# More slab places, a split softmax and earlier row sums in the cross-attention of a hybrid decoder layer

## The diff under test

- The ring can have further regions: `region` adds a tensor whose units may hold slabs of a stated range of positions in the queue. During head 0 the query blocks 8 to 15 of RB, not yet written, give two more places ("wx0", for slabs up to the first query slab that head 1 fills). At head 3 the activations RA, whose last reader is done, give four more ("wx1").
- `softmax` makes maximum, exponentials and sums as before; reciprocal and division are put in a list and are made after the first unit of the next fill, or ahead of the next transposes.
- The norm sums of the first query product are made before its block 11, those of the first FFN product after its block 13, instead of after the product.
- In the last w_xo loop one square is made for every second block, all on ScalarE, with the additions alternating between VectorE and GpSimd; the remaining eight follow after the loop. A fourth buffer for squares lies where the FFN's cached rows are loaded (pcg).

```diff
--- before.py
+++ after.py
@@ -205,6 +205,9 @@
         self.head = 0
         self.live = {}
         self.limit = 1 << 30
+        self.where = {}
+        self.regs = []
+        self.region(ws, 0, 1 << 30)
 
     def add(self, src, *shape):
         self.q.append((src, shape))
@@ -215,20 +218,39 @@
             n *= x
         return n, -(-n // UNIT)
 
+    def region(self, t, lo, hi):
+        self.regs.append((t, 0 if not self.regs else self.regs[-1][2], t.shape[1] // UNIT, lo, hi))
+        t, a, n, lo, hi = self.regs[-1]
+        self.regs[-1] = (t, a, a + n, lo, hi)
+
+    def place(self, i, u):
+        for r, (t, a, b, lo, hi) in enumerate(self.regs):
+            if not lo <= i < hi:
+                continue
+            b = min(b, self.units) if r == 0 else b
+            for x in ([self.head] if r == 0 else []) + list(range(a, b)):
+                if x + u <= b and not any(x < q and p < x + u for (p, q) in self.live.values()):
+                    return r, x
+        return None
+
+    def flat(self, r, at, n):
+        t, a = self.regs[r][0], self.regs[r][1]
+        return t[:, (at - a) * UNIT:(at - a) * UNIT + n]
+
     def pump(self):
         while self.issued < min(len(self.q), self.limit):
             i = self.issued
             n, u = self.need(i)
-            ok = [x for x in [self.head] + list(range(self.units)) if x + u <= self.units
-                  and not any(x < b and a < x + u for (a, b) in self.live.values())]
-            if not ok:
+            ok = self.place(i, u)
+            if ok is None:
                 return
-            at = ok[0]
+            r, at = ok
             src, shape = self.q[i]
-            flat = self.ws[:, at * UNIT:at * UNIT + n]
-            self.S.load('pool', flat, src)
+            self.S.load('pool', self.flat(r, at, n), src)
             self.live[i] = (at, at + u)
-            self.head = at + u
+            self.where[i] = r
+            if r == 0:
+                self.head = at + u
             self.issued += 1
 
     def get(self):
@@ -238,7 +260,7 @@
         n, u = self.need(i)
         at = self.live[i][0]
         shape = self.q[i][1]
-        flat = self.ws[:, at * UNIT:at * UNIT + n]
+        flat = self.flat(self.where[i], at, n)
         names = ['a', 'b', 'c'][:len(shape)]
         if len(shape) == 1:
             return i, flat
@@ -520,6 +542,10 @@
                 cnt['F'] += 1
             n = cnt[o]
             cnt[o] += 1
+            if (h, o, n) == (1, 'q', 0):
+                at_q2 = len(ring.q)
+            if (h, o, n) == (3, 'K', 0):
+                at_h3 = len(ring.q)
             if o == 'K':
                 ring.add(cmk_d[h, n], 16, 256)
             elif o == 'V':
@@ -528,6 +554,7 @@
                 ring.add(w_xq[2 * (h + 1) + n], KC, 256)
             else:
                 ring.add(w_xo[h - 1, n], 4, 1024)
+    at_w3 = len(ring.q)
     for n in range(2):
         ring.add(w_xo[3, n], 4, 1024)
     di = 0
@@ -1113,11 +1140,14 @@
 
     i, w = ring.get()
     i2, w2 = ring.get()
+    ring.region(at("wx0", [128, 4 * UNIT], BF16, RBo + 8 * NT * 2), 0, at_q2)
+    ring.pump()
     p0, p1 = pset_next(), pset_next()
     for k in range(KC):
+        if k == 11:
+            stats([accx], C3, [pc, pd], rstdx, rstdx)
         unit_k(p0, lambda kk: w[:, kk, 0:128], xa, k, k == 0, k == KC - 1)
         unit_k(p1, lambda kk: w[:, kk, 128:256], xa, k, k == 0, k == KC - 1)
-    stats([accx], C3, [pc, pd], rstdx, rstdx)
     STT(t3(RB[:, 0, :]), v3(p0), XSC, t3(rstdx[:, :]), MUL, MUL)
     STT(t3(RB[:, 1, :]), v3(p1), XSC, t3(rstdx[:, :]), MUL, MUL)
     ring.free(i)
@@ -1138,9 +1168,18 @@
         for i in range(m):
             A_(dst[0:n, i * 256:(i + 1) * 256], src[:, i, :], AF.Exp, scale=1.0, bias=stat[0:n, c0 + i:c0 + i + 1],
                accum=stat[0:n, c0 + 2 + i:c0 + 3 + i])
-        RCP(sm, sm)
-        for i in range(m):
-            TS(dst[0:n, i * 256:(i + 1) * 256], dst[0:n, i * 256:(i + 1) * 256], stat[0:n, c0 + 2 + i:c0 + 3 + i], MUL)
+
+        def norm():
+            RCP(sm, sm)
+            for i in range(m):
+                TS(dst[0:n, i * 256:(i + 1) * 256], dst[0:n, i * 256:(i + 1) * 256], stat[0:n, c0 + 2 + i:c0 + 3 + i], MUL)
+        norms.append(norm)
+
+    norms = []
+
+    def flush():
+        while norms:
+            norms.pop(0)()
 
     def wo_unit(w, p, dm, j):
         for ci, (a, b) in enumerate(C3):
@@ -1155,13 +1194,20 @@
                 for ci, (a, b) in enumerate(C3):
                     S.mms([(pa[:, ci, 0:b - a], w[:, k, j * 128:(j + 1) * 128], RA[:, k, a:b], k == 0, k == KC - 1) for k in range(KC)])
                     STT(RB[:, blk, a:b], pa[:, ci, 0:b - a], XSC, rstdx[:, a:b], MUL, MUL)
+                if j == 0:
+                    flush()
         else:
             for j in range(8):
                 wo_unit(w, h - 1, 8 * n + j, j)
+                if j == 0:
+                    flush()
         ring.free(i)
 
     late = []
     for h in range(4):
+        if h == 3:
+            ring.region(at("wx1", [128, 8 * UNIT], BF16, RAo), at_h3 + 1, at_w3)
+            ring.pump()
         for dc in range(4):
             AC(padded(qpad[:, dc, :]), RB[:, 4 * h + dc, 0:64].rearrange("p (g i t) -> p g i t", g=4, i=4))
         AC(qpad[:, :, 544:548], RB[:, 4 * h:4 * h + 4, 64:68])
@@ -1264,10 +1312,20 @@
     Fz, foff = stack(Zo, [("rstdf", [128, NT], F32), ("accf", [128, NT], F32), ("gtl", [128, FC, 34], F32), ("pcg", [128, FC, 32], F32)])
     assert foff <= TOP
     rstdf, accf, gtl, pcg = Fz["rstdf"], Fz["accf"], Fz["gtl"], Fz["pcg"]
-    sqf = [at("sqf%d" % i, [128, NT], F32, o) for i, o in enumerate([Eo, Eo + 4384, OFF["gtl"]])]
+    sqf = [at("sqf%d" % i, [128, NT], F32, o) for i, o in enumerate([Eo, Eo + 4384, OFF["gtl"], OFF["pcg"]])]
     accg = at("accg", [128, NT], F32, Eo + 8768)
     accs = [accf, accg]
-    lag = []
+    sn = [0]
+
+    def square():
+        dm = sn[0]
+        sn[0] += 1
+        if dm < 2:
+            A_(accs[dm][:, :], RH[:, dm, :], AF.Square)
+        else:
+            A_(sqf[dm % 4][:, :], RH[:, dm, :], AF.Square)
+            TT(accs[dm % 2][:, :], accs[dm % 2][:, :], sqf[dm % 4][:, :], ADD, eng='pool' if dm % 2 else 'dve')
+
     for n in range(2):
         i, w = ring.get()
         for j in range(8):
@@ -1276,18 +1334,11 @@
             unit(pset, lambda k: w[:, k, j * 128:(j + 1) * 128], lambda k: RB[:, 12 + k, :], nk=4, order='k' if dm == 0 else 'c')
             TT(t3(RH[:, dm, :]), v3(pset), t3(RH[:, dm, :]), ADD)
             A_(RA[:, dm, :], RH[:, dm, :], AF.Copy, scale=gains[:, GI['ffn'], dm:dm + 1])
-            if dm < 2:
-                A_(accs[dm][:, :], RH[:, dm, :], AF.Square)
-            elif dm % 3 == 2:
-                TT(sqf[0][:, :], RH[:, dm, :], RH[:, dm, :], MUL, eng='pool')
-                TT(accs[0][:, :], accs[0][:, :], sqf[0][:, :], ADD, eng='pool')
-            else:
-                A_(sqf[1 + dm % 3][:, :], RH[:, dm, :], AF.Square)
-                if lag:
-                    TT(accs[1][:, :], accs[1][:, :], lag.pop(0)[:, :], ADD)
-                lag.append(sqf[1 + dm % 3])
+            if dm % 2:
+                square()
         ring.free(i)
-    TT(accs[1][:, :], accs[1][:, :], lag.pop(0)[:, :], ADD)
+    while sn[0] < KC:
+        square()
     S.load('sp', pcg[:, :, :], cffn_d.rearrange("p (j r) -> p j r", j=FC))
     gs = at("gs", [128, NT], F32, Eo)
     cc = at("cc", [128, NT], F32, Eo + 4384)
@@ -1315,7 +1366,8 @@
             for k in range(KC):
                 unit_k(pa, lambda kk: w[:, 0, kk, :], xa, k, k == 0, k == KC - 1)
                 unit_k(pb, lambda kk: w[:, 1, kk, :], xa, k, k == 0, k == KC - 1)
-            stats(accs, C3, [pc, pd], rstdf, rstdf)
+                if k == 13:
+                    stats(accs, C3, [pc, pd], rstdf, rstdf)
             pg, pu = pa, pb
             un[0] = 0
         else:
```

## The computation

```python
def cross_attn(hn, mk, mv, w_q, w_o):
    b, t, _ = hn.shape
    q = (hn @ w_q).reshape(b, t, X_HEADS, X_HD)
    s = jnp.einsum('bthd,bmhd->bhtm', q, mk).astype(jnp.float32) * (X_HD ** -0.5)
    p = jax.nn.softmax(s, axis=-1).astype(mv.dtype)
    o = jnp.einsum('bhtm,bmhd->bthd', p, mv).reshape(b, t, D_MODEL)
    return o @ w_o


def conv_ffn(hn, prev, w_g, w_u, c_w, c_b, w_d):
    gc, new_prev = causal_conv(hn @ w_g, prev, c_w)
    return (jax.nn.silu(gc + c_b) * (hn @ w_u)) @ w_d, new_prev


def layer(x, conv_prev, s0, ffn_prev, mk, mv, nm, w_in, ...):
    m, conv_new, s_new = mixer(rmsnorm(x, nm), ...)
    h = x + m
    h = h + cross_attn(rmsnorm(h, nx), mk, mv, w_xq, w_xo)
    f, ffn_new = conv_ffn(rmsnorm(h, nf), ffn_prev, w_fg, w_fu, fc_w, fc_b, w_fd)
    return h + f, conv_new, s_new, ffn_new
```

## Where the time went without the edit

| | |
|---|---|
| time, median of 3 runs | 2225.39 us (2221.05 to 2344.08) |
| profiled execution, its time | 2222.16 us |
| profiled execution, span of the slowest core | 2221.1 us (cores 2202.6 to 2221.1) |
| TensorE busy | 2015.6 us, 91% of the span |
| VectorE / ScalarE / GpSimd busy | 954.2 / 473.3 / 293.6 us |
| granted TensorE clock, mean by core | 0.959 to 0.966 |
| DMA moved | 233.22 MB, mean 105 GB/s |
| chain that ended last | TensorE 82%, DMA 9%, VectorE 4%, ScalarE 3% |

### Its profile

How to read it: one execution, slowest core, us unless ns; L and a number is a source line. 1 busy time by engine, 2 the same in 40 slices (tenths; PEclk the granted TensorE clock), 3 DMA queues, 4 the chain that set the end, 5 groups by cost and what they waited for, 6 DMA issues and landing times.

```text
span 2221.1 us, 33502 instructions; the slowest of 8 cores (2202.6 to 2221.1 us)
## 1 busy us (share of the span) xinstructions
PE 2015.6 (91%) x13822; PEld 1294.0 (58%) x13822; DVE 954.2 (43%) x1446; ACT 473.3 (21%) x753; POOL 293.6 (13%) x280
## 2 busy tenths in 40 slices
PE   3768998879999999799977999999999999999995
PEld 1547777545665665355544666666666666666653
DVE  4543311335663332155656454433434334433447
ACT  4544211211331221111134201101101101100132
POOL 1000000001111000000014212102201201111243
PEclk9879999989999999899989999999999999999997
DMA  9334875766246745979883343344334433443324
GB/s 242 82 100 72 162 126 108 167 163 168 60 77 140 169 74 101 165 140 159 158 163 58 58 76 68 66 76 77 69 65 76 76 71 64 76 76 69 66 51 162
DMA packets 45334, 233.22 MB, mean 105 GB/s; under 512 B 4816, under 2 KB 11520, under 8 KB 25344
## 3 DMA queue, kind: packets, MB, share of 16 engines
q0 software_dynamic: 24144, 170.37, 43.4%
q1 hardware_dynamic: 21040, 60.71, 8.3%
HBM read 378.47 MB, written 22.96 MB: 181 GB/s over the span
## 4 chain that ended last, share of the span: by engine, by line
PE 82%; DMA 9%; DVE 4%; ACT 3%; issue 2%; POOL 0%; SPq 0%; DVEq 0%; ACTq 0%; POOLq 0%
PE pa L154 47%; PE pb L154 30%; PE pc L154 3%; PE pd L154 2%; DMA s_ws<-w_xv 2%; DMA s_stg<-x_all 2%; DMA s_ws<-w_xq 2%; DVE s_RH L406 1%; DVE s_RH L394 1%; DMA s_ws<-w_conv 1%; DMA s_ws<-w_xo 1%; DMA o_mv<-s_ostg 1%; DMA s_stgp<-x_pre 1%; DMA s_ws<-w_v 0%; ACT s_scr L387 0%
## 5 line engine op out<-in xcount | busy, mean ns | idle before, releaser
L154 PE MATMUL pa<-s_RA,s_ws 128*128 128x364 bf16 x4464 | 723.2, 319 | 31.0 <-DMA s_ws<-w_conv 14.2
L154 PEld LDWEIGHTS pa<-s_RA,s_ws 128*128 128x128 bf16 x4464 | 431.7, 97 | 291.9 <-issue 44.2
L154 PE MATMUL pb<-s_RA,s_ws 128*128 128x364 bf16 x2384 | 390.6, 320 | 8.1 <-DVE s_gs L402 4.6
L154 PE MATMUL pa<-s_RB,s_ws 128*128 128x364 bf16 (+2 forms) x2112 | 349.7, 322 | 24.6 <-DVE s_RH L394 17.0
L154 PEld LDWEIGHTS pb<-s_RA,s_ws 128*128 128x128 bf16 x2384 | 232.7, 98 | 150.7 <-issue 16.1
L154 PEld LDWEIGHTS pa<-s_RB,s_ws 128*128 128x128 bf16 x2112 | 206.7, 98 | 155.4 <-issue 38.1
L154 PE MATMUL pb<-s_RB,s_ws 128*128 128x364 bf16 (+2 forms) x1536 | 252.8, 319 | 6.0 <-DVE s_RH L394 2.2
L394 DVE TENSOR_TENSOR s_RH<-pa,s_RH 128x364 f32<-128x364 f32 (+3 forms) x224 | 161.9, 725 | 137.2 <-PE pa L154 127.6
L154 PEld LDWEIGHTS pb<-s_RB,s_ws 128*128 128x128 bf16 x1536 | 149.4, 97 | 97.1 <-issue 9.3
L394 DVE TENSOR_TENSOR s_gs<-pb,s_rstdf 128x1092 f32<-128x1092 f32 x43 | 55.7, 1296 | 261.8 <-PE pb L154 261.8
L406 DVE SCALAR_TENSOR_TENSOR s_cc<-s_gs,s_cf,s_cc 128x1027 f32<-128x1027 f32 (+3 forms) x176 | 125.1, 771 | 68.5 <-ACT s_cc L387 68.5
(11 more groups left out here) (364 smaller groups left out, 1626.3 us busy)
## 6 DMA issues: line engine op xcount, KB each, us to landing
s_ws<-w_fgu POOLq DMA_DIRECT2D x44, 1024.0 KB, 9.0
s_ws<-w_fd POOLq DMA_DIRECT2D x22, 1024.0 KB, 9.0
s_ws<-cache_mem_k POOLq DMA_DIRECT2D x16, 1024.0 KB, 13.2
s_ws<-cache_mem_v POOLq DMA_DIRECT2D x16, 1024.0 KB, 11.3
s_ws<-w_conv POOLq DMA_DIRECT2D x8, 1536.0 KB, 12.1
s_stg<-x_all SPq DMA_DIRECT2D x8, 1092.0 KB, 17.8
s_RH<-x_all SPq DMA_DIRECT2D x16, 546.0 KB, 26.4
s_ws<-w_xk POOLq DMA_DIRECT2D x8, 1024.0 KB, 10.9
```

The source lines that it names most:

```text
L154: last = pe.matmul(o, lhsT=l, rhs=r, start=st, stop=sp, skip_group_check=True)
```

## Measured

The edit saved 1.1% of the run time.

The changed kernel takes 2198.57 us (median) against 2223.79 us for the kernel before: 25.2 us less, ratio 0.9888 with a 95% interval of 0.9871 to 0.9905. The profiled execution took 2195.86 us, with a span of 2194.7 us on its slowest core (2181.0 to 2194.7 over the eight). Counts of matmuls and bytes moved are the same as before (13822 and 233.22 MB), so the difference is in when things run, and in which engine makes the squares.

The account below looks back on a forecast made before the run. TensorE was taken to bound most of 800 to 1216 us, slab loads head 0. Gains 16 + 4 + 8 + 5 = 33 us, less 5 us of new slab waits, gave 28 us: 2197 us, range 2181 to 2212.

Parts of the forecast that it names:

- Two slabs at 6.2 us each give back 12 us of waiting in head 0, and 4 us of lowered clock: 16 us: Head 0, 900 to 930 us: two early slab places recover 12 of 15.2 us waiting plus about 4 us of clock.
- Row sums begun at block 11 hide 4 us: First query product, around 840 us: starting the row sums early hides most of 4.7 us idle, 4 us gained.
- the 4.7 us idle that were counted on: Idle time around 840 us, most of which the early row sums were to hide, for 4 us.
- Deferred divisions bring 6 us and 2 us of clock: Fill banks: VectorE, free to empty them, shrinks three s_RH waits by 6 us together, plus 2 us of clock.
- The four places in the activations at head 3 remove 3.7 and 1.9 us of waiting, 5 us: Head 3: places in free activations remove the second cache_mem_v wait, 3.7 us, and w_xo's 1.9; 5 us counted.
- 5 us come back as new slab waits in heads 1 and 2: Heads 1 and 2: loads run at over 90%, so 5 us of the gain return as new slab waits.
- At the FFN entry nothing changes: FFN entry: no gain expected; the stall for late sums eats what early sums save of the 4.6 us wait.
- The late readiness of the sums: FFN entry: GpSimd adds make the sums ready some 18 us after the last residual, after block 13 wants them.
- The rival of the forecast: Extra slabs only move waits to heads 1 and 2, FFN entry loses 8 us: 2229 us; no separate chance given.
- its second half: FFN entry: late squares, with the cache_ffn load held behind them, cost 8 us.

## Review

### Why the prediction was right, and where it was right by luck

The forecast was 2197 us, 28 us less, in a range of 2181 to 2212; the kernel took 2198.57 us, 25.2 us less by the medians and 24.9 by the ratio (0.9888, 0.9871 to 0.9905).

The main cause of the measured outcome is the two slab places in the query blocks that are still unused in head 0. Without them the changed kernel took 2212 us instead of 2198, 14.1 us more; they alone, put into the kernel before, brought 13.8 us. They let two slabs of 1 MB load while the DMA engines were partly idle (share 0.39 before and 0.66 after at 800 to 842 us, 0.37 and 0.59 at 842 to 862 us, means of eight cores), and head 0, which had been waiting for slabs, went from 66.6 to 54.4 us. The second cause is the deferred division of the softmax: with it undone the kernel took 2206 us, 8.3 us more.

Point by point, with stages as means of eight cores:

- *Two slabs at 6.2 us each give back 12 us of waiting in head 0, and 4 us of lowered clock: 16 us.* Right in kind, smaller. Head 0 fell by 12.2 us, of which 9.5 us were waits for slabs (15.0 to 5.5 us) and 2.7 us the rest, in the main clock (granted 0.60 to 0.79 before and 0.89 to 1.00 after, at 900 to 930 us); the runs with and without the places say 14 us. The Trainium skill, "DMA: Bandwidth & Descriptors", section Specifications, gives about 358 GB/s from HBM for one core. The slabs are float32 in HBM and bf16 on chip, so the 172 GB/s that the trace counts on the written side, with the engines full, are 344 GB/s read, just below that figure: in this stretch the trace agrees.
- *Row sums begun at block 11 hide 4 us.* Right in kind, smaller: 37.3 to 34.5 us, 2.8 us. Of the 4.7 us idle that were counted on, 1.2 us stood ahead of the product and remain; the wait behind the sums fell from 3.4 to 1.4 us. The granted clock at 800 to 862 us was below full on three of the eight cores before (0.90 on core 0) and full on all eight after. No run takes this part out by itself; the stage is what shows it.
- *Deferred divisions bring 6 us and 2 us of clock.* Right: 8.3 us by the runs, 8.8 by the stage. In a kernel without the four places at head 3 they bring more, 11.1 us of the stage.
- *The four places in the activations at head 3 remove 3.7 and 1.9 us of waiting, 5 us.* Right alone, wrong beside the deferred divisions. With the divisions made at once, head 3 took 56.1 us with the places and 61.7 without them, 5.6 us; with the divisions deferred, 54.7 and 56.9 us, and taking the places out cost only 1.3 us, inside the noise. The step that failed was to add this term to the one before it as if each had its own time to save. With TensorE no longer held up by VectorE, the loads were what head 3 waited for: the DMA engines ran at 1.02 of their share and 172 GB/s, and a w_xo slab issued 33 us before its use landed no sooner than one issued 13 us before it.
- *5 us come back as new slab waits in heads 1 and 2.* Wrong in place, near in size. With and without the early places heads 1 to 3 took 206.0 and 206.1 us, so nothing comes back from those. But where the divisions are deferred the waits for slabs are 4.0 us longer (6.4 against 2.4 us), nearly all at the end of head 3.
- *At the FFN entry nothing changes.* Wrong by 6 us, the largest single miss. With the squares and the sums as before the kernel took 2192 us, 6.0 us less. The late readiness of the sums was forecast (18 us after the last residual; measured, from 1160 to 1179 us), and a stall of TensorE was too. What the term left out is what a stall costs beyond itself. On the slowest core the first product grew by 5.5 us. TensorE stood 4.1 us for GpSimd, and the two blocks of the product left behind the sums (1.9 us) did not cover the chain that makes the scale, so a wait of 2.8 us came on top: 6.9 us of waiting where 4.6 stood before. The other 3.1 us are the six pairs of matmuls of the sums, which took 6.8 instead of 3.7 us, each pair 1.4 us instead of 0.77. The granted clock of the stage was 0.83 on the slowest core against 0.91 before. The Trainium skill, "TensorE: Matmul & The Clock Gate", Part 1, says that the engine has two levels, 1.2 and 2.4 GHz, and falls to the lower one when idle; the sums at nearly twice their time after a wait agree with it.

So the nearness of the total is in good part luck. By the stages the forecast had 3.8 us too much for head 0, 1.2 us too much for the first query product and 6.3 us too much at the FFN entry. Against these stand 4.7 us too little for heads 1 to 3, where 8 us were forecast net of what comes back and 12.7 measured; 0.3 us in the rest; and 3.2 us of the 24.9 that the touched stages do not hold, half of them ahead of the first query product. The rival of the forecast, that the extra slabs would only move the waits to heads 1 and 2, fell with the run without them; its second half, late squares costing 8 us at the FFN entry, was nearly true. Its 2229 us are not the sum of its own terms: 33 us less the 16 of head 0, and 8 us lost, make 2216 us.

### What to carry to other kernels

Before giving a prefetch queue more room, look at the DMA share just ahead of the wait: two places bought 14 us where the engines stood partly idle ahead of a stall, and four places bought 2 us or nothing where they were nearly full (0.90 and more). Two savings in one stage are not to be added before it is asked what the stage waits for when the first is made: these four places saved 5.6 us of head 3 while VectorE held TensorE up, and 2.2 us once it did not. In an engine's queue, put an instruction that waits for another engine behind those that are ready: moving divisions of 0.2 to 0.5 us past the additions that free PSUM banks was worth 8 us. And when work is made to start inside a product, make sure that its inputs are ready by then: sums begun at block 13 were worth 2.5 us of their stage with the inputs ready (24.9 to 22.4 us), and the stage became 5.6 us longer than before when the squares were made late.

### What the runs showed of the hardware

VectorE and GpSimd slow each other when both add float32 from SBUF. An addition of 128x1092 takes 1.30 us on VectorE alone and 2.50 us on GpSimd alone. Side by side, four on each took 13.29 and 13.49 us, 3.3 to 3.4 us each, so the pair gave two additions in 3.4 us where one after the other they take 3.8 us: sharing them out won almost nothing. The Trainium skill, "SBUF — State Buffer", section Terms, says that the two engines take turns on one pair of ports, held for a whole instruction. That would make 3.8 us for each of a pair; measured are 3.3 to 3.4 us, so the runs agree in kind and the measured figure is 0.4 to 0.5 us shorter. An addition with one input in PSUM was not slowed: 1.29 us while GpSimd's ran, which took 2.49 us. By these figures GpSimd's last four additions, had they not been slowed, would have ended 3.5 us sooner (10.0 instead of 13.5 us); that is an estimate of what the sharing has in the 4.1 us stall at the FFN entry, and no run shows it.

```profile
1133.81 1.30 DVE L416 TENSOR_TENSOR s_accf<-s_accf,s_sqf 128x1092 f32<-128x1092 f32 x1 [2.41 <-ACT s_sqf L409]
...
1139.96 2.50 POOL L416 TENSOR_TENSOR s_accg<-s_accg,s_sqf 128x1092 f32<-128x1092 f32 x1 [26.21 <-ACT s_sqf L409]
...
1152.14 2.49 POOL L416 TENSOR_TENSOR s_accg<-s_accg,s_sqf 128x1092 f32<-128x1092 f32 x1 [9.16 <-ACT s_sqf L409]
...
1152.53 1.29 DVE L416 TENSOR_TENSOR s_RH<-pa,s_RH 128x1092 f32<-128x1092 f32 x1 [0.56 <-PE pa L154]
```

The first two are each engine without the other's float32 additions from SBUF, the last two the pair with one input in PSUM, all in the changed kernel (core 3); four on each side by side are the rows of 13.29 us (VectorE) and 13.49 us (GpSimd) in the timeline of its FFN entry.
